# A third mixer with two-sum taps, eight taps on TensorE and no GpSimd

**Trace summary.** The page is one execution under the profiler, slowest core; times in us unless marked ns, Lnnn a source line. Parts: engine busy times, 40 slices in busy tenths (PEclk is TensorE's granted clock), DMA queues, the critical chain, the costliest instruction groups (busy, mean ns, idle before and its releaser), DMA issues.

```text
span 2505.3 us, 31008 instructions
## 1 busy us (share of the span) xinstructions
PE 2369.5 (95%) x10780; PEld 1895.7 (76%) x10780; DVE 1338.2 (53%) x1844; ACT 992.0 (40%) x1478; POOL 251.1 (10%) x193
## 2 busy tenths in 40 slices
PE   8999999989998799999999989999987977999998
PEld 6888887767776588888877678888875645888887
DVE  5444445556565544443455476554269985755523
ACT  4222225565566532232234444333233334433322
POOL 0000002333444100000000010000011220100000
PEclk9999999999999899999999999999998968999999
DMA  4233312232222123232232122223211211223331
GB/s 166 92 100 108 104 65 87 81 107 74 85 71 82 42 100 100 92 116 96 73 104 93 59 72 101 96 92 122 87 63 57 66 34 66 65 96 100 111 102 47
DMA packets 61604, 217.77 MB, mean 87 GB/s; under 512 B 7600, under 2 KB 12208, under 8 KB 61536
## 3 DMA queue, kind: packets, MB, share of 16 engines
q1 hardware_dynamic: 60368, 214.76, 25.5%
q10 hardware_dynamic: 1168, 2.12, 0.3%
HBM read 214.73 MB, written 2.12 MB: 87 GB/s over the span
## 4 chain that ended last, share of the span: by engine, by line
PE 82%; DVE 9%; issue 3%; ACT 2%; SPq 2%; DMA 1%; DVEq 0%; ACTq 0%; POOL 0%; POOLq 0%
PE bank L1679 25%; PE bank L1680 25%; PE bank L1681 25%; DVE m_acc L1268 3%; SPq L190 1%; PE bank L551 1%; DMA raw<-in_w_in 1%; DVE wL L1672 1%; DVE m_later L1255 1%; PE bank L541 1%; PE bank L527 1%; PE bank L599 1%; ACT m_prob L240 0%; PE bank L513 0%; PE bank L976 0%
## 5 line engine op out<-in xcount | busy, mean ns | idle before, releaser
L1679 PE MATMUL bank<-H,wH 128*128 128x512 f32 x3012 | 1202.1, 399 | 47.4 <-DVE wL L1672 18.3
L1681 PE MATMUL bank<-H,wL 128*128 128x512 f32 x3012 | 1182.8, 393 | 0.0
L1680 PE MATMUL bank<-L,wH 128*128 128x512 f32 x3012 | 1182.7, 393 | 0.0
L1672 DVE TENSOR_TENSOR wL<-raw,wH 128x1024 fp32r<-128x1024 f32 (+1 forms) x357 | 468.8, 1320 | 638.5 <-ACT wH L1667 638.4
L1679 PEld LDWEIGHTS bank<-H,wH 128*128 128x128 f32 x3012 | 572.3, 190 | 184.8 <-issue 33.6
L1681 PEld LDWEIGHTS bank<-H,wL 128*128 128x128 f32 x3012 | 571.6, 190 | 121.8
L1680 PEld LDWEIGHTS bank<-L,wH 128*128 128x128 f32 x3012 | 572.5, 190 | 119.8 <-issue 4.3
L1667 ACT ACTIVATE wH<-raw 128x1024 fp32r<-128x1024 f32 (+1 forms) x357 | 391.5, 1105 | 245.3 <-PE bank L1681 207.3
L1872 ACT ACTIVATE H<-prod 128x512 f32 (+1 forms) x88 | 55.6, 632 | 243.4 <-DVE prod L1937 243.4
L1917 DVE TENSOR_TENSOR gate_s<-bank,rstd 128x512 f32<-128x512 f32 x88 | 60.8, 690 | 107.3 <-PE bank L1681 105.5
L646 POOL TENSOR_TENSOR m_bias<-m_run,m_mask 128x256 f32<-128x256 f32 x64 | 76.3, 1230 | 406.8 <-DMA m_run<-in_rpb 406.8
(11 more groups left out here) (258 smaller groups left out, 1765.7 us busy)
## 6 DMA issues: line engine op xcount, KB each, us to landing
raw<-in_w_ffn_gu SPq DMA_DIRECT2D x88, 512.0 KB, 3.4
raw<-in_w_in SPq DMA_DIRECT2D x56, 512.0 KB, 4.5
raw<-in_w_ffn_down SPq DMA_DIRECT2D x32, 704.0 KB, 4.2
raw<-in_w_up_2a SPq DMA_DIRECT2D x44, 512.0 KB, 3.4
raw<-in_w_up_2b SPq DMA_DIRECT2D x44, 512.0 KB, 3.4
raw<-in_w_in_even SPq DMA_DIRECT2D x24, 512.0 KB, 4.5
raw<-in_w_down_2a SPq DMA_DIRECT2D x16, 704.0 KB, 4.4
raw<-in_w_down_2b SPq DMA_DIRECT2D x16, 704.0 KB, 4.1
```

The lines of the kernel that those rows point to most:

```text
L1672: dve.tensor_tensor(w_l, raw_at(st, j), w_h.bitcast(F32), ALU.subtract).then_inc(S.lo_done, 1)
L1679: pe.matmul(out, w_h, xh[:, k0 + k], start=start and k == ks[0], stop=False)
L1680: pe.matmul(out, w_h, xl[:, k0 + k], start=False, stop=False)
L1681: last = pe.matmul(out, w_l, xh[:, k0 + k], start=False, stop=stop and k == ks[-1])
```

**Timings so far.**

| | us |
|---|---|
| median of 3 executions (2505.46 to 2509.01) | 2508.78 |
| the profiled execution's own time | 2507.15 |
| its span in the profile | 2505.3 |
| TensorE busy | 2369.5 (95%) |
| VectorE busy | 1338.2 (53%) |
| ScalarE busy | 992.0 (40%) |
| GpSimd busy | 251.1 (10%) |

**Reference program.**

```python
def odd_mixer(h, w_in, w_out, w_cc, b_cc, ln_g, ln_b):     # h = rms_norm(x, g)
    a, gate, q, k, v = jnp.split(h @ w_in, [512, 1024, 1536, 2048], axis=-1)
    g = a * jax.nn.sigmoid(gate)
    g = causal_dwconv(g, w_cc) + b_cc                       # 31 taps, per feature
    y_c = jax.nn.silu(layer_norm(g, ln_g, ln_b))
    y_d = stick_breaking(heads(q), heads(k), heads(v))
    return jnp.concatenate([y_c, y_d], axis=-1) @ w_out

def stick_breaking(q, k, v):      # in blocks of 128 queries; before: key earlier than query
    z = einsum("qd,kd->qk", q, k) / sqrt(64)
    log_beta = log_sigmoid(z)
    log_rest = where(before, log_beta - z, 0.0)
    later = cumsum(log_rest, reverse=True) - log_rest
    a = where(before, exp(log_beta + later), 0.0)
    return einsum("qk,kd->qd", a, v)
```

**Modification.** The order of the weight units is now a fixed list of 24 (`STICK_UNITS`), without a loop: the first four are a and gate of two tiles, then q, k, v, and four new units "c" that hold eight of the 31 taps as diagonal 128x128 matrices. A "c" unit makes 24 TensorE products with a rounded and a low copy of the gated signal. VectorE makes the other 23 taps, alternately into two sums that it joins at the end, and adds TensorE's part with the bias.

All projections read the tiles `site.u`, which are not yet multiplied by the norm's 1/rms; VectorE multiplies a, gate and k by it when it takes them, and for q and v the factor enters as a per-row scale of the sigmoids and of v's copy by position. The normalised copy (`normal_act`, `normal_dve`) is not made. The mask is added by TensorE as a product of an identity with the mask in PSUM. VectorE multiplies the attention weights. In `enter_dve` VectorE adds the squares that GpSimd added, at all three stages that are entered so. The squares of the layer norm are summed in PSUM by four products. Both y halves now lie at other tiles.

The diff, cut to its core; of the new mixer the lines that are added are shown, and those that were there before stand in the kernel above. The order of ScalarE's calls and parts of the order of TensorE's are left out.

```diff
@@ -684,6 +681,13 @@
     return Names(sp=sp, act=act, dve=dve, pe=pe, pool=pool, y_ready=y_ready, late=(6, 7))
+STICK_UNITS = (("a", 0), ("g", 0), ("a", 1), ("g", 1), ("q", 0), ("k", 0), ("v", 0), ("a", 2), ("g", 2), ("q", 1), ("k", 1),
+               ("v", 1), ("c", 0), ("a", 3), ("g", 3), ("q", 2), ("k", 2), ("v", 2), ("c", 1), ("q", 3), ("k", 3), ("v", 3),
+               ("c", 2), ("c", 3))
+CC_TAPS = 31
+VE_TAPS = CC_TAPS - 8
...
@@ -1091,430 +1095,611 @@
...
+    bank, S, scratch, col = k.bank, k.S, k.scratch, k.col
+    at_unit = {unit: n for n, unit in enumerate(STICK_UNITS)}
+    FIRST_BANK = (4, 5, 6, 7)
+    PAD, SUMS = CC_TAPS - 1, VE_TAPS + 1
     k.free("m3", site.scratch)
+    gs = scratch("m3", "gs", [2, SEQ])
+    ar = scratch("m3", "ar", [2, SEQ])
+    gp = scratch("m3", "gp", [2, PAD + SEQ])
+    gpH = scratch("m3", "gpH", [2, PAD + SEQ], F32R)
+    gpL = scratch("m3", "gpL", [2, PAD + SEQ], F32R)
+    acc = scratch("m3", "acc", [2, SEQ])
     cv = scratch("m3", "cv", [4, SEQ])
     qk = scratch("m3", "qk", [2, SEQ])
     vT = scratch("m3", "vT", [SEQ])
     rest = scratch("m3", "rest", [2, SEQ])
+    beta = scratch("m3", "beta", [4, SEQ])
     later = scratch("m3", "later", [2, SEQ + 2])
     awT = scratch("m3", "awT", [2, SEQ])
     v_tok = scratch("m3", "v_tok", [4, P])
     zeros = scratch("m3", "zeros", [SEQ])
     before = scratch("m3", "before", [P])
+    beforeR = scratch("m3", "beforeR", [P], F32R)
+    identR = scratch("m3", "identR", [P], F32R)
     ln_sq = scratch("m3", "ln_sq", [2, SEQ])
     ln_sum = scratch("m3", "ln_sum", [SEQ])
+    r_v = scratch("m3", "r_v", [4])
+    r_pos = scratch("m3", "r_pos", [4])
+    r_neg = scratch("m3", "r_neg", [4])
+    M = k.sems("m3_", "zeroed mask_loaded rounded ev_g ev_a ev_q ev_k ev_v ev_c sg gp gp_hi gp_lo cv r_tr r_ev v_tr v_ev "
+                      "scores sig scan aw a_tr a_ev pv y_hi y_low ln_add ln_mean ln_c ln_sq ln_var ln_rs ln_g silu yc_hi "
+                      "yc_low")
+    def unit_bank(n):
+        return bank[FIRST_BANK[n] if n < 4 else (1, 0, 2)[(n - 4) % 3]]
+    def unit_done(role, p):
+        n = at_unit[role, p]
+        return st.done(n // 4, n % 4)
+    def out_of(role, p):
+        return unit_bank(at_unit[role, p])[:]
...
+        def gate(p):
+            act.wait_ge(M.ev_g, p + 1)
+            act.activation(gs[:, p % 2], gs[:, p % 2], ACT.Sigmoid).then_inc(M.sg, 1)
+        def gp_high(p):
+            act.wait_ge(M.gp, p + 1)
+            if p == 0:
+                act.wait_ge(M.zeroed, 3)
+            if p >= 2:
+                act.wait_ge(S.mm_done, unit_done("c", p - 2))
+                act.wait_ge(M.gp_lo, p - 1)
+            act.activation(gpH[:, p % 2], gp[:, p % 2], ACT.Copy).then_inc(M.gp_hi, 1)
+        def take_q(p):
+            act.wait_ge(S.mm_done, unit_done("q", p))
+            wait(act, M.scores, 8 * p)
+            act.activation(qk[:, 0], out_of("q", p), ACT.Copy).then_inc(M.ev_q, 1)
+        def take_v(p):
+            act.wait_ge(S.mm_done, unit_done("v", p))
+            wait(act, M.v_tr, p)
+            act.activation(vT[:], out_of("v", p), ACT.Copy).then_inc(M.ev_v, 1)
+        def tokens_v(p):
+            act.wait_ge(M.v_tr, p + 1)
+            wait(act, M.pv, 8 * p)
+            for n in range(4):
+                act.activation(v_tok[:, n], bank[3][:, P * n:P * n + P], ACT.Copy, scale=r_v[:, n:n + 1])\
+                   .then_inc(M.v_ev, 1)
+        def sig(p, i):
+            w = score_tile(i)
+            for hh in range(2):
+                s = 2 * i + hh
+                act.wait_ge(M.scores, 8 * p + s + 1)
+                wait(act, M.scan, 8 * p + s - 1)
+                act.activation(rest[:, hh, 0:w], bank[4 + hh][:, 0:w], ACT.Sigmoid, scale=r_neg[:, i:i + 1])\
+                   .then_inc(M.sig, 1)
+                wait(act, M.a_tr, 4 * p + i - 1)
+                act.activation(beta[:, s % 4, 0:w], bank[4 + hh][:, 0:w], ACT.Sigmoid, scale=r_pos[:, i:i + 1])\
+                   .then_inc(M.sig, 1)
+        def take_awT(p, i):
+            w = score_tile(i)
+            act.wait_ge(M.a_tr, 4 * p + i + 1)
+            wait(act, M.pv, 8 * p + 2 * i)
+            if i < 2:
+                act.activation(awT[:, :, 0:w], bank[6][:, 0:2 * w].rearrange("p (h n) -> p h n", h=2), ACT.Copy)\
+                   .then_inc(M.a_ev, 2)
+            else:
+                for hh, b in enumerate((6, 3)):
+                    act.activation(awT[:, hh, 0:w], bank[b][:, 0:w], ACT.Copy).then_inc(M.a_ev, 1)
...
+        def lo(n):
+            if n < len(STICK_UNITS):
+                k.split_lo(dve, st, n // 4, n % 4)
+            else:
+                k.split_lo(dve, after, 0, n - len(STICK_UNITS))
+        def scaled(role, p, dst, done):
+            dve.wait_ge(S.mm_done, unit_done(role, p))
+            dve.wait_ge(S.rstd_done, site.norm + 1)
+            dve.tensor_tensor(dst, out_of(role, p), k.rstd_mix[:], ALU.mult).then_inc(done, 1)
+        def gate_and_a(p):
+            wait(dve, M.gp, p - 1)
+            scaled("g", p, gs[:, p % 2], M.ev_g)
+            scaled("a", p, ar[:, p % 2], M.ev_a)
+        def take_k(p):
+            wait(dve, M.scores, 8 * p)
+            scaled("k", p, qk[:, 1], M.ev_k)
+        def gated(p):
+            dve.wait_ge(M.sg, p + 1)
+            dve.wait_ge(M.ev_a, p + 1)
+            if p >= 2:
+                dve.wait_ge(M.cv, SUMS * (p - 1))
+                dve.wait_ge(M.gp_lo, p - 1)
+            dve.tensor_tensor(gp[:, p % 2, PAD:PAD + SEQ], gs[:, p % 2], ar[:, p % 2], ALU.mult).then_inc(M.gp, 1)
+        def gp_low(p):
+            dve.wait_ge(M.gp_hi, p + 1)
+            if p >= 2:
+                dve.wait_ge(S.mm_done, unit_done("c", p - 2))
+            dve.tensor_tensor(gpL[:, p % 2], gp[:, p % 2], gpH[:, p % 2].bitcast(F32), ALU.subtract).then_inc(M.gp_lo, 1)
+        def taps(p, first, last):
+            for n in range(first, last):
+                w, src, dst = col("w_cc_2", 4 * n + p), gp[:, p % 2, n:n + SEQ], acc[:, n % 2]
+                if n == 0:
+                    dve.wait_ge(M.gp, p + 1)
+                wait(dve, M.cv, SUMS * p + n - 1)
+                if n < 2:
+                    wait(dve, M.cv, SUMS * p)
+                    dve.tensor_scalar(dst, src, w, None, ALU.mult).then_inc(M.cv, 1)
+                else:
+                    dve.scalar_tensor_tensor(dst, src, w, dst, ALU.mult, ALU.add).then_inc(M.cv, 1)
+        def both(p):
+            dve.wait_ge(M.cv, SUMS * p + VE_TAPS)
+            dve.tensor_tensor(cv[:, p], acc[:, 0], acc[:, 1], ALU.add).then_inc(M.cv, 1)
+        def with_pe_taps(p):
+            dve.wait_ge(S.mm_done, unit_done("c", p))
+            dve.wait_ge(M.cv, SUMS * (p + 1))
+            dve.scalar_tensor_tensor(cv[:, p], out_of("c", p), col("b_cc_2", p), cv[:, p], ALU.add, ALU.add)\
+               .then_inc(M.ev_c, 1)
+        def scan(p, s):
+            w = score_tile(s // 2)
+            dve.wait_ge(M.sig, 16 * p + 2 * s + 1)
+            wait(dve, M.aw, 8 * p + s - 1)
+            out = later[:, s % 2, SEQ - w:SEQ]
+            dve.tensor_tensor_scan(out=out[:, ::-1], data0=rest[:, s % 2, 0:w][:, ::-1], data1=zeros[:, 0:w], initial=1.0,
+                                   op0=ALU.mult, op1=ALU.add).then_inc(M.scan, 1)
+        def aw(p, s):
+            w = score_tile(s // 2)
+            dve.wait_ge(M.sig, 16 * p + 2 * s + 2)
+            dve.wait_ge(M.scan, 8 * p + s + 1)
+            dve.tensor_tensor(beta[:, s % 4, 0:w], beta[:, s % 4, 0:w], later[:, s % 2, SEQ - w + 1:SEQ + 1], ALU.mult)\
+               .then_inc(M.aw, 1)
+        def weights(p, i):
+            scan(p, 2 * i)
+            scan(p, 2 * i + 1)
+            aw(p, 2 * i)
+            aw(p, 2 * i + 1)
+        def y_lower(p):
+            dve.wait_ge(M.y_hi, p + 1)
+            dve.tensor_tensor(k.L[:, site.y + 4 + p], bank[7][:], k.H[:, site.y + 4 + p].bitcast(F32), ALU.subtract)\
+               .then_inc(M.y_low, 1)
+        gate_and_a(0)
...
+        gate_and_a(1)
+        dve.memset(gp[:, :, 0:PAD], 0.0).then_inc(M.zeroed, 1)
+        dve.memset(later[:, :, SEQ:SEQ + 1], 1.0).then_inc(M.zeroed, 1)
         dve.memset(zeros[:], 0.0).then_inc(M.zeroed, 1)
         dve.wait_ge(M.zeroed, 3)
+        gated(0)
+        taps(0, 0, 3)
+        lo(6)
+        gp_low(0)
+        taps(0, 3, 8)
+        lo(7)
+        take_k(0)
+        taps(0, 8, 13)
+        lo(8)
+        taps(0, 13, 15)
+        weights(0, 0)
+        taps(0, 15, 18)
+        lo(9)
+        taps(0, 18, 20)
+        weights(0, 1)
+        gated(1)
+        taps(0, 20, VE_TAPS)
+        both(0)
+        lo(10)
+        gate_and_a(2)
+        weights(0, 2)
+        taps(1, 0, 3)
+        lo(11)
+        gp_low(1)
+        weights(0, 3)
+        taps(1, 3, 6)
+        lo(12)
+        take_k(1)
+        taps(1, 6, 13)
+        lo(13)
+        y_lower(0)
+        weights(1, 0)
+        taps(1, 13, 18)
+        lo(14)
+        with_pe_taps(0)
+        weights(1, 1)
```

(324 more changed lines are left out.)

373 lines of the change are left out of this document (64 added, 309 removed).

**Estimate beforehand.** VectorE was taken to limit the third mixer; 61 us out and 32 in would bring 175 us to about 155. These 20 us, 2 in the tail and 1 at each of three boundaries make 25: 2484 us, range 2467 to 2500.

**After the run.** New time over old: 0.9894, so faster.

The changed kernel takes 2480.49 us (median of 4, 2478.16 to 2484.5), beside 2507.71 us for the kernel before. The ratio is 0.9894, 95% interval 0.9877 to 0.9911: 27 us or 1.1% faster. The profiled execution took 2478.16 us.

A forecast was written before the change was run, and what follows sets the result against it.

The forecast's parts named there:

- VectorE is the limit before: Third mixer, about 1885 to 2082 us: VectorE is the limit, busy 165.1 of the 175.0 us up to 2060 us.
- The sum: VectorE's work in the third mixer: 61 us out and 32 in, so about 136 us needed where it was busy 165.
- TensorE becomes as full as VectorE: Third mixer: TensorE needs about 141 us, VectorE about 136; with waits on either side about 155 us instead of 175.
- TensorE's price for the tap units, 21.3 us: Third mixer: TensorE gets 96 more products of 0.222 us, 21.3 us.
- A tap falls from 0.852 to 0.75 us: Third mixer: 36 of 120 chained taps leave VectorE and the mean tap falls to about 0.75 us, some 37 us in all.
- GpSimd's work moves to VectorE and its slowing ends: Third mixer: VectorE gains GpSimd's 32 weight products, about 13.7 us; its remaining taps are no longer slowed by GpSimd.
- The tail keeps its length but for 2 us: Tail with the layer norm: same length but for 2 us, since sums of squares move to TensorE.
- Three boundaries give 1 us each: Three boundaries: VectorE takes over the sum of squares, 4.8 us, and loses GpSimd's slowing; 1 us counted for each.
- The strongest way to be slower: Third mixer: tap units wait for late gp splits, holding attention and projections back; 2516 us, chance of slower 0.07.

**Why the prediction was right, and which of its steps were not.**

The main cause: VectorE set the pace of the third mixer, and the change takes so much off it that TensorE, with no gap and at full clock for 145 us, becomes the limit. The two large pieces were measured one at a time. Leaving the normalised copy out of the old kernel (with the norm's factor left out of three of the four bodies) gave 10.3 us of the 27. Putting the eight taps back from TensorE to VectorE in the new kernel cost 15.0 us. That kernel kept the tap units, though, with some 11 us of VectorE's work for them (splits 4.9, low parts 2.9, additions 3.0), so against a kernel without tap units the move is probably worth less than 15.0; that kernel was not measured. For the same reason the rest of the change is not to be read off the remainder: with all taps on VectorE and the tap units kept, the new kernel gained 11.8 us in the mixer and the copy alone 10.0.

- **VectorE is the limit before.** Right. It was busy 165.1 of 175.0 us; the copy's 16 operations, reckoned at 11.0 us, were worth 10.3 when they were left out alone. (The sum took 0.686 us for the eight products too; they last 0.750, so the 16 are 11.4 us.)
- **But only just, inside the loop's bodies.** The sum took each microsecond of VectorE as one of the stage. With the taps in two sums alone the old kernel gained 2.7 us (6.0 by the profiles of the mixer), though seven taps took 4.71 us instead of 6.12. The masks then waited for TensorE, which waited for ScalarE between transposes, and the two bodies of the loop took 43.52 and 42.15 us instead of 43.87 and 43.67. At the start of the stage nothing stood behind VectorE: with the copy left out the bodies kept their length and nearly the whole gain lay before them. In the bodies TensorE's order stood close behind. In the new kernel its waits for ScalarE's copies of the transposes fell from 16.8 us in 14 waits to 0.4 in one. The prediction did not name this second half. That the new order was needed for the gain in the bodies is argued from this and not shown: the new order alone, with all of the old VectorE work, was not tried.
- **TensorE becomes as full as VectorE, each needing some 136 to 141 us, and 155 us come out with waits on either side.** The size was near, the picture was not. From the mixer's start to the product that makes the layer norm's mean the new kernel gains 18.5 us, where 20 were forecast. But TensorE is busy 145.00 of 145.00 us with clock 1.00 and VectorE 125.90. With seven of eight TensorE taps left out, 20 us of its work, the kernel took 2472.9 us, 7.6 less: TensorE was the limit, and VectorE had room for about half of that.
- **TensorE's price for the tap units, 21.3 us.** About right: the 96 products start 0.23 to 0.24 us apart, some 22.5 us. The 32 mask products, 7.0 us of busy time, were not in the sum of TensorE.
- **A tap falls from 0.852 to 0.75 us.** Mis-sized. In the old loop one chained tap of 0.76 us began 0.90 us after the last, 0.785 outside the loop; in the new kernel seven taps take 4.73 us, 0.67 each, as neighbours do not depend on each other. So the busy time of all taps fell by 43 us, from 104.1 to 60.7, where 37 was reckoned. The two sums were not needed: with the 23 taps in one chain the new kernel took 2481.65 us, its mixer 0.3 us longer.
- **GpSimd's work moves to VectorE and its slowing ends.** The two terms nearly cancel: with the 32 products back on GpSimd the mean tap was 856 ns instead of 746, VectorE's busy time in the stage 157.7 us instead of 155.5, and the kernel took 2480.59 us against 2480.49. The equal time alone would not show it, as TensorE is the limit there. The Trainium skill, in GPSIMD Engine Reference, section 1, says that GpSimd's SBUF interfaces are shared with VectorE and contend with its instructions of two SBUF inputs; the two tap durations agree with it.
- **The tail keeps its length but for 2 us.** It was shorter than that: from the product that makes the mean to the first output product that waits for the norm, 17.5 us before (2064.39 to 2081.90) and 12.9 after (2042.59 to 2055.49). From the mean product's end to the variance product's end it went from 8.0 us to 3.4, as squares are summed in PSUM while they come and a copy of y no longer lies between. The mean product itself took 1.72 us before and 0.87 after. The prediction did not have the 2.4 us behind the tail: 39 output products instead of 30 come before the wait for the norm, so nine fewer are left behind it.
- **Three boundaries give 1 us each.** None did. At the first entry the lead over the old kernel is 3.25 us before and 3.30 behind it, at the mixer's own none is gained, at the last it is 28.80 before and 28.97 behind. The eight L tiles of the last did fall from 1.264 us to about 0.75, and VectorE reached its next weight splits 3.2 us sooner, but that end did not set the stage's.
- **The strongest way to be slower, tap units that wait for the late split of gp.** It did not come: no wait of TensorE for gp's low part stands among the waits of the stage.

The 2484 us forecast and the 2480.5 measured lie so near each other partly by luck, as the errors had both signs: 3 us for the boundaries where 0.2 came and 20 for the stage where 18.5 came, against 2 for the tail where 4.6 came and nothing for the output products where 2.4 came.

The longest wait of TensorE that is left lies in the new kernel's last tile: it waits 7.1 us for a weight split that VectorE reaches only after scans and attention weights (2.7 us), the last taps and their joining (2.7), with the clock at half for the next nine products (0.43 us from start to start).

**What to carry to other kernels.**

Before work is taken off the engine that sets the pace, look how far the next engine is behind in the same stretch, and whether it waits for a third one; here VectorE's saving was worth nearly its full length where nothing followed behind (10.3 of 11.4 us) and a fraction where TensorE's order did (two sums shortened the two bodies of the loop by 0.35 and 1.5 us, though some 3 us were freed in the first of them). Moving taps to an engine with gaps pays by closing those gaps, and stops when it is full: putting eight taps back cost 15 us, and taking seven of them off TensorE without giving them to VectorE gained 7.6 of 20. A number between none and eight was not tried. A single accumulation that an in-order engine repeats can be split in two for nothing but an addition, but look first whether that engine is still the limit.

**What the runs showed of the hardware that was not expected.**

Two `scalar_tensor_tensor` of 128x512 that depend on each other start 0.785 us apart outside a loop and 0.90 in a loop, where the waited value hangs on the loop's counter, though each lasts 0.75 to 0.76; whether the loop or that value costs the difference was not told apart. Independent ones start 0.67 us apart, in the loop too, so 0.08 us of one lies over the next. The Trainium skill, in VectorE: DVE Perf Modes, section "The DRAIN you can't avoid", says that the next operation waits for the pipe to empty, and that one that is not held starts earlier; the 0.67 us agree with the second. It also reports there, for copies, that a semaphore after each costs nothing extra. Here both forms signal a semaphore after each tap and only the distance of the wait differs, and waiting for the result just written costs 0.11 us a tap outside the loop (0.785 against 0.67); for these taps the measurement decides.

TensorE's granted clock was 1.00 in all 145 us in which it had no gap and 0.93 over the same stretch before, when it was busy 124.9 of them. After its wait of 7.1 us for VectorE the next products started 0.43 us apart instead of 0.23, that is at 1.2 instead of 2.4 GHz. The Trainium skill, in TensorE: Matmul & The Clock Gate, Part 1, calls the lower one the default that activity releases; these rows agree.
